# Layer norm's sums by a 128-wide weight of 1/1024, its root over 128 columns, its silus and stores for two granules at a time

## The chip, the cores and the metric

One Trainium2 chip, all 8 cores. The batch has 8 sequences and each core computes one whole sequence, with no exchange between cores. The metric is the device time of the slowest core in microseconds. The kernel before has a median of 1936.03 us in 3 runs (1929.17 to 1940.97).

## The reference

One layer of a hybrid decoder on 2064 positions (16 meta tokens ahead of 2048) of 1024 channels. In short, with `u` the RMS-normalised input:

```python
p = u @ w_in                                   # glu (2 x 1024), q, k, v, two gates
u1 = a * sigmoid(gate)                         # glu halves
y = depthwise causal conv, 31 taps (u1) + dw_b
mu = mean(y); xc = y - mu; var = mean(xc * xc) # over the 1024 channels
y = silu(xc * rsqrt(var + 1e-5) * ln_g + ln_b)
y_conv = y @ w_conv_out
y_attn = stick_breaking_attention(q, k, v) @ w_attn_out
mix = (g_conv * y_conv + g_attn * y_attn) @ w_o
h = h + rms_norm(mix); u = rms_norm(h)
h = h + rms_norm((silu(u @ A) * (u @ B)) @ w_ffn_out)
```

The stick-breaking attention needs, for each head and each query, a running product over the keys of 1 - sigmoid(z); the kernel does it as a scan on VectorE. The change touches only the layer norm and the silu behind it.

## The kernel before

**Units.** The first two thirds of the kernel are ordered by attention. Head pair p (8 of them) and query block i (16 of them) make 128 units; pairs go up and down through the blocks in turn, so the number of keys of a unit rises from 144 to 2064 and falls back. For each unit TensorE makes the scores in chunks (`Z`, L1445 and L1449), ScalarE takes their sigmoid (L1080, into one of three buffers `om`), VectorE scans each of the two heads (`SC`, L1285) and takes differences (`MU`, L1294, into `aw`), a DMA transposes them, and TensorE multiplies with the values (`AV`, L1465). VectorE's and ScalarE's queues are strictly in order.

**Filling.** Everything else of the first two branches is a script of pieces that the planner (`make_plan`, with the functions `conv_script`, `ln_script` and `co_script`) deals out among the units 13 to 117: each piece has a cost (`piece_cost`, `elem_cost`), and the sum of the costs over the sum of keys sets how much is dealt to a unit. First comes the convolution (its output is stored to `y_d`, fp32, channels by positions), then the layer norm mixed with the attention gates (`gt`), then the product with `w_conv_out` (`co`) with the convolution gates (`gc`). The tail (output projection and FFN) follows after all 128 units and is not touched.

**Layer norm.** The 2048 positions are 16 granules G of 128 positions. Channels are on the partitions here (8 chunks of 128), so that the mean over channels is a sum over partitions and chunks. For a granule the steps are, with the planner's names:
- `LL`: GpSimd issues the load of the granule into one of four buffers `yg` (L1003). From the fifth on it waits for the silus of the granule four before it.
- `LC`, `LQ`: ScalarE writes a bf16 copy and the squares to `lnb` (L1189, L1192).
- `ls`: TensorE multiplies each chunk, as the stationary operand, with one column of ones (L1518, 16 matmuls of one column): positions on the partitions, two columns. They lie in one of the PSUM banks 6 and 7, which the gates use too. ScalarE takes them out, divided by 1024 (L1139, `lst`).
- `LP`: GpSimd makes the variance and its root, four operations on one column (L1042, L1044, L962, L964; the last is the power -0.5).
- `LD`: VectorE multiplies the identity with both columns (L1336, L1338, `dg`), and `lb`: TensorE multiplies a matrix of ones with it in fp32 (L1523), which lays mean and root on all partitions (bank 5).
- `E5`: VectorE subtracts the mean and multiplies by the root, on 128x1024 (L1347, L1350). The planner puts this some 1400 keys of scanning behind `lb`.
- `LS`, `LO`: ScalarE takes the silu in 8 instructions of 128 columns (L1199), and issues the store of the granule to `ycs_d` (L1164). Silu and sigmoid need different tables of ScalarE, and each change is a table load.

The steps of neighbouring granules overlap: `LS` of a granule is placed three granules behind its `LC`.

## Time and profile before

| | |
|---|---|
| median of 3 runs | 1936.03 us |
| runs | 1929.17, 1936.03, 1940.97 us |
| span of the profiled execution (slowest core, core 2) | 1920.6 us |
| what the median has beyond that span | 15.4 us |
| spans of the 8 cores | 1897.3 to 1920.6 us |
| TensorE, VectorE, ScalarE, GpSimd busy | 80%, 65%, 39%, 13% |

The device time of the profiled execution itself is not listed apart from its span; the last instruction of a core and the first are 1920.6 us apart on the slowest, and the median of the timed runs is 15.4 us above it. All times of day in this document count from the first instruction of the core. "Busy" leaves out waiting; an engine's idle time is put down to what ended it. TensorE's granted clock is in parts of full speed. The attention units end near 1262 us, and the layer norm's stage, from the unit in which its first copies come near to the first unit behind it, is 651 to 961 us.

### The profile page before, as it was taken

Reading aid. Unit: us, or ns where it says so; the run is one execution under the profiler, and the core shown is the slowest. Engines: PE = TensorE matmul, PEld = TensorE weight load, DVE = VectorE, ACT = ScalarE, POOL = GpSimd, SP = SyncE. Lnnn points to the kernel's source line nnn. Section 1 sums busy time; section 2 is a strip of 40 time slices with the busy share of each in tenths; the row PEclk is TensorE's granted clock in tenths of the full one; section 3 lists DMA queues with packets and bytes.
Section 4 is the critical chain, followed back from the end, with each engine's and each line's share of the span. In section 5 each row is a group of like instructions: output and inputs, shape, how many; then the busy total and the mean of one; then the engine's idle time right before and its main releaser. Section 6 shows DMA issues by size and latency. Waiting matters only on the chain.

```text
span 1920.6 us, 29242 instructions; the slowest of 8 cores (1897.3 to 1920.6 us)
## 1 busy us (share of the span) xinstructions
PE 1527.0 (80%) x10472; PEld 711.3 (37%) x10472; DVE 1247.3 (65%) x913; ACT 741.2 (39%) x1189; POOL 257.5 (13%) x351
## 2 busy tenths in 40 slices
PE   3578996998987874476398686569899989989998
PEld 2334442443453432133234233223334434434443
DVE  3899996899997875778689699946322232232222
ACT  4644443444443467876554344102211121121110
POOL 3211000001001042533300100001110010010000
PEclk9789997999998997678699788777789999999999
DMA  7598989868959897958996968896775342352231
GB/s 164 102 131 102 148 128 133 113 108 113 165 103 141 154 151 131 179 115 151 159 167 141 149 158 188 205 280 201 205 210 142 143 175 97 137 183 99 99 110 44
DMA packets 483262, 279.51 MB, mean 146 GB/s; under 512 B 408736, under 2 KB 445728, under 8 KB 474672
## 3 DMA queue, kind: packets, MB, share of 16 engines
q1 hardware_dynamic: 347872, 192.15, 45.1%
q0 software_dynamic: 99024, 55.06, 21.6%
q10 hardware_dynamic: 36224, 30.42, 6.1%
q8 instruction: 88, 1.44, 0.3%
q14 instruction: 54, 0.44, 0.1%
HBM read 194.20 MB, written 55.57 MB: 130 GB/s over the span
## 4 chain that ended last, share of the span: by engine, by line
PE 53%; DMA 13%; DVE 12%; issue 10%; ACT 5%; SPq 4%; POOL 2%; ACTq 1%; DVEq 0%; POOLq 0%
PE pp L1570 13%; PE pp L1634 8%; PE pp L1617 8%; PE pp L1621 7%; DVE om L1285 5%; PE pp L1509 5%; DVE aw L1294 4%; SPq L871 3%; PE pp L1593 3%; PE pp L1445 3%; DMA aT<-aw 3%; DMA ycs<-ycs_d 2%; DMA h<-x 2%; PE pp L1465 2%; PE pp L1494 2%
## 5 line engine op out<-in xcount | busy, mean ns | idle before, releaser
L1285 DVE TENSOR_TENSOR_SCAN om<-om,ones 128x144 f32<-128x144 f32 (+15 forms) x256 | 618.2, 2445 | 67.9 <-ACT om L1080 67.5
L1080 ACT ACTIVATE om<-pp 128x832 f32<-128x832 f32 (+12 forms) x352 | 294.2, 840 | 465.6 <-PE pp L1445 253.8
L1294 DVE TENSOR_TENSOR aw<-om 128x144 bf16<-128x144 f32 (+15 forms) x256 | 321.3, 1296 | 25.1 <-DMA aT<-aw 25.1
L1396 DVE TENSOR_TENSOR hT<-pp,sl 128x512 bf16<-128x512 f32 x88 | 60.2, 690 | 247.8 <-PE pp L1621 231.2
L1617 PE MATMUL pp<-u2T,wsl 128*128 128x512 bf16 x704 | 180.7, 403 | 28.7 <-DVE hT L1396 24.6
L1621 PE MATMUL pp<-u2T,wsl 128*128 128x512 bf16 x704 | 174.6, 393 | 0.0
L1570 PE MATMUL pp<-uT,wq 128*128 128x512 bf16 (+1 forms) x576 | 139.8, 383 | 41.8 <-ACT uT L1089 14.4
L1249 ACT ACTIVATE sl<-pp 128x512 f32<-128x512 f32 x88 | 52.5, 597 | 278.7 <-PE pp L1617 275.9
L1634 PE MATMUL pp<-wfo,hT 128*128 128x512 bf16 x704 | 152.6, 379 | 4.2 <-DVE hT L1396 4.2
L1465 PE MATMUL pp<-aT,vp 128*64 128x256 bf16 (+1 forms) x1280 | 90.7, 295 | 76.6 <-DMA aT<-aw 76.3
L1570 PE MATMUL pp<-uT,wsl 128*128 128x512 bf16 (+1 forms) x640 | 134.4, 352 | 13.9 <-ACT ys L1146 5.4
L1509 PE MATMUL pp<-ubf,Dg 64*64 64x512 bf16 x1984 | 123.5, 388 | 23.2 <-ACT al L1115 9.8
L1445 PE MATMUL pp<-kp,qp 64*128 64x416 bf16 (+12 forms) x704 | 126.8, 361 | 17.7 <-ACT om L1080 17.5
L1617 PEld LDWEIGHTS pp<-u2T,wsl 128*128 128x128 bf16 x704 | 71.0, 102 | 120.0 <-issue 55.3
L962 POOL TENSOR_SCALAR st<-st 128x1 f32<-128x1 f32 x48 | 18.1, 378 | 683.4 <-ACT sqj L1226 314.6
L1465 PEld LDWEIGHTS pp<-aT,vp 128*64 128x64 bf16 x1280 | 71.2, 121 | 99.8 <-issue 97.4
L1405 DVE SCALAR_TENSOR_TENSOR tmpA<-pp,st,gbcC 128x1024 f32<-128x1024 f32 x16 | 20.5, 1284 | 132.4 <-POOL st L964 132.4
L1621 PEld LDWEIGHTS pp<-u2T,wsl 128*128 128x128 bf16 x704 | 71.2, 101 | 91.0 <-issue 22.8
L1634 PEld LDWEIGHTS pp<-wfo,hT 128*128 128x128 bf16 x704 | 68.6, 98 | 88.2 <-issue 6.1
L1570 PE MATMUL pp<-uT,gaw 128*128 128x512 bf16 x256 | 76.4, 444 | 30.7 <-ACT lst L1139 25.7
L1570 PE MATMUL pp<-ycs,wco 128*128 128x512 bf16 x256 | 71.0, 418 | 31.8 <-DMA ycs<-ycs_d 31.8
L1570 PEld LDWEIGHTS pp<-uT,wq 128*128 128x128 bf16 x576 | 49.8, 102 | 108.6 <-issue 69.9
(109 smaller groups left out, 1694.3 us busy)
## 6 DMA issues: line engine op xcount, KB each, us to landing
wsl<-wffin_bf SPq DMA_DIRECT2D x44, 1024.0 KB, 5.7
gtL<-gt_d SPq DMA_DIRECT2D x32, 512.0 KB, 5.3
wsl<-wo_bf SPq DMA_DIRECT2D x12, 1024.0 KB, 6.2
wffin_bf<-w_ffn_in POOLq DMA_DIRECT2D x22, 512.0 KB, 16.9
xt<-x SPq DMA_DIRECT2D x16, 512.0 KB, 4.9
y_d<-ys ACTq DMA_DIRECT2D x32, 256.0 KB, 4.9
yg<-y_d POOLq DMA_DIRECT2D x16, 512.0 KB, 5.1
gt_d<-sgt ACTq DMA_DIRECT2D x32, 256.0 KB, 3.9
```

Source lines behind the costliest of these rows:

```text
L871: e.dma_start_transpose(out=aT[k % 2][:, 0:i + 2, h, cs:cs + 128], in_=aw[u % 3][:, h, b:E + 112]).then_inc(tr[u % 3], 16)
L1080: e.activation(out=om[s][:, :, b + off:b + off + w], in_=ppv(n % 2)[:, :, 0:w], func=AF.Sigmoid, scale=-0.125).then_inc(om_done, 1)
L1285: e.tensor_tensor_scan(out=keys, data0=keys, data1=ones1[:, 0:1].to_broadcast([128, n]), initial=1.0, op0=ALU.mult, op1=ALU.mult).then_inc ...
L1294: e.tensor_tensor(out=aw[u % 3][:, h, b:E], in0=om[u % 3][:, h, b + 1:E + 1], in1=om[u % 3][:, h, b:E], op=ALU.subtract).then_inc(mu_done, 1)
L1396: e.tensor_tensor(out=hT[:, hc, :], in0=bank(2 * fi + 1)[:, :], in1=sl[fi][:], op=ALU.mult).then_inc(f_dve, 1)
L1445: ins = e.matmul(ppv(n % 2)[:, h, 0:w], qp[p % 2][64 * h:64 * h + 64, 128 * i:128 * i + 128], kp[p % 2][64 * h:64 * h + 64, off:off + w], ...
L1465: ins = e.matmul(bank(4)[64 * h:64 * h + 64, c0:256], vp[p % 2][:, kb, 64 * h:64 * h + 64], aT[k % 2][:, kb, h, c0:256], start=kb == 0, st ...
L1509: ins = e.matmul(bank(6 + half)[64 * tb:64 * tb + 64, :], Dg[64 * half:64 * half + 64, j, :], ubf[c % 2][64 * half:64 * half + 64, t0:t0 + ...
L1570: ins = e.matmul(bank(bb)[:, :n], w[:, kc, ws], src[:, kc, us], start=kc == 0, stop=kc == KC - 1)
L1617: ins = e.matmul(bank(2 * fi)[:, :], wsl5[b][:, kc, fi * 128:(fi + 1) * 128], u2T[g % 2][:, kc, :], start=kc == 0, stop=kc == KC - 1)
L1621: ins = e.matmul(bank(2 * fi + 1)[:, :], wsl5[b][:, kc, 256 + fi * 128:256 + (fi + 1) * 128], u2T[g % 2][:, kc, :], start=kc == 0, stop=kc ...
L1634: ins = e.matmul(pp[pi][:, 512 * s:512 * s + 512], hT[:, hc, 128 * tt:128 * tt + 128], wfo[:, hc, 512 * s:512 * s + 512], start=hc == 0, s ...
```

## The change

The sums over the channels are made by a stationary 128x128 matrix of 1/1024, so that mean and mean square come out on all 128 partitions at once, as 256 columns over 8 matmuls into bank 5. ScalarE squares the mean into `rsd` (128x128), VectorE subtracts it from the mean square and then subtracts the mean from the granule. GpSimd adds epsilon and takes the power -0.5 on 128 columns (two operations on 128x128), and VectorE multiplies the granule by it (`EM`, a step of its own, some 1000 keys of scanning behind `E5`). The steps `LP`, `LD` and `lb` go. The silus are taken for two granules in one instruction (256 columns, 8 instructions for a pair), and the store too, so that `LS` and `LO` come 8 times, not 16. The buffers `yg` are two of two granules. The costs of the planner change: `lb` goes, `LS` costs 1.2 for two granules where it cost 1.0 for one. The sum of all pieces falls by 15.4 of 649.3, so each unit gets a little less. The first load of the layer norm moves from unit 74 to unit 76, the last silu from unit 93 to unit 91.

```diff
@@ ln_script @@
-    for b in range(NG + 3):
-        if 3 <= b:
-            s.append(("LS", b - 3))
...
-        if 2 <= b < NG + 2:
-            s += pieces_of(("lb", b - 2))
...
+    for b in range(NG):
+        s += [("LC", b), ("LQ", b)]
         s += gate()
+        s += pieces_of(("ls", b))
+        if b % 2 == 0:
+            s += gate()
+        if b % 2 == 0 and b:
+            s.append(("LS", b // 2 - 1))
+            s += [("LL", b + k) for k in (2, 3) if b + k < NG]
...
@@ make_plan @@
+    def flushm():
+        plan.append(("EM", pendm.pop(0)[0][1]))
...
+        while pendm and work[0] - pendm[0][1] >= 1000:
+            flushm()
...
+            elif job[0] == "ls":
                 while pend5:
                     flush5()
...
@@ gpsimd @@
-            e.memset(onesb[:], 1.0).then_inc(k_const, 1)
+            e.memset(onesb[:], 1.0 / D).then_inc(k_const, 1)
...
-                    e.tensor_tensor(out=var, in0=mean, in1=mean, op=ALU.mult).then_inc(lp_done, 1)
-                    e.wait_ge(lp_done, 4 * G + 1)
-                    e.tensor_tensor(out=var, in0=lst[:, c + 1:c + 2], in1=var, op=ALU.subtract).then_inc(lp_done, 1)
-                    e.wait_ge(lp_done, 4 * G + 2)
-                    reciprocal_root(var, var, LN_EPS, [128, 1], lp_done, 4 * G + 2)
+                elif kind == "E5" and it[1][0] == "ls":
+                    G = it[1][1]
+                    e.wait_ge(ln_var, G + 1)
+                    reciprocal_root(rsd[G % 2][:], rsd[G % 2][:], LN_EPS, [128, 128], rs_ln, 2 * G)
@@ scalar @@
-                        e.activation(out=lst[:, c:c + 2], in_=bank(bb)[:, 0:2], func=AF.Copy, scale=1.0 / D).then_inc(ev6, 1)
+                        e.activation(out=rsd[job[1] % 2][:], in_=bank(5)[:, 0:128], func=AF.Square).then_inc(ev6, 1)
...
-                        ins = e.activation(out=yst[:, c, :], in_=yg[G % 4][:, c, :], func=AF.Silu,
-                                           scale=ln_g(c), bias=ln_b(c))
+                        ins = e.activation(out=yst[:, c, :].rearrange("p (s n) -> p s n", s=2), in_=yg[G % 2][:, :, c, :],
+                                           func=AF.Silu, scale=ln_g(c), bias=ln_b(c))
@@ vector @@
-                    e.tensor_scalar(out=dg[G % 2][:, 0:128], in0=ident[:], scalar1=lst[:, c:c + 1], scalar2=None,
-                                    op0=ALU.mult).then_inc(ld_dg, 1)
...
+                    e.wait_ge(ev6, ev_n["sq", G])
+                    e.tensor_tensor(out=rsd[G % 2][:], in0=msq, in1=rsd[G % 2][:], op=ALU.subtract).then_inc(ln_var, 1)
+                    e.tensor_tensor(out=ygt, in0=ygt, in1=mean.unsqueeze(1).to_broadcast([128, KC, 128]),
+                                    op=ALU.subtract).then_inc(ev5, 1)
+                elif kind == "EM":
...
+                    e.wait_ge(rs_ln, 2 * G + 2)
+                    e.wait_ge(ev5, ev_n[("ls", G)])
+                    e.tensor_tensor(out=ygt, in0=ygt, in1=rsd[G % 2][:].unsqueeze(1).to_broadcast([128, KC, 128]),
+                                    op=ALU.mult).then_inc(ln_done, 1)
@@ tensor @@
-                        for k in range(2):
-                            e.wait_ge(ln_cp, 2 * G + k + 1)
-                            for c in range(KC):
-                                ins = e.matmul(bank(bb)[:, k:k + 1], lnb[k][:, c, :], onesb[:, 0:1], start=c == 0, stop=c == KC - 1)
...
-                        e.matmul(bank(5)[:, 0:256], onesf[:], dg[G % 2][:], start=True, stop=True).then_inc(f5_mm, 1)
+                        e.wait_ge(ln_cp, 2 * G + 2)
+                        for c in range(KC):
+                            ins = e.matmul(bank(5)[:, 0:256], onesb[:], lnb[:, c].rearrange("p a n -> p (a n)"),
+                                           start=c == 0, stop=c == KC - 1)
```

How it moves VectorE's instructions, at one of the two longest units (2064 keys). In these rows the scan is called SCALAR_TENSOR_TENSOR. Before:

```order
L1285 SCALAR_TENSOR_TENSOR om_58<-om_58,ones_47 128x2064
L1336 TENSOR_SCALAR dg_106<-ident,lst 128x128
L1338 TENSOR_SCALAR dg_106<-ident,lst 128x128
L1347 TENSOR_TENSOR yg_102<-yg_102,pp 128x1024
L1350 TENSOR_TENSOR yg_102<-yg_102,pp 128x1024
L1285 SCALAR_TENSOR_TENSOR om_58<-om_58,ones_47 128x2064
L1336 TENSOR_SCALAR dg_105<-ident,lst 128x128
L1338 TENSOR_SCALAR dg_105<-ident,lst 128x128
L1347 TENSOR_TENSOR yg_99<-yg_99,pp 128x1024
L1350 TENSOR_TENSOR yg_99<-yg_99,pp 128x1024
L1294 TENSOR_TENSOR aw_61<-om_58 128x2064 x2
```

With the change, the same unit:

```order
L1274 SCALAR_TENSOR_TENSOR om_58<-om_58,ones_47 128x2064
L1336 TENSOR_TENSOR yg_100<-yg_100,rsd_54 128x1024
L1328 TENSOR_TENSOR rsd_55<-pp,rsd_55 128x128
L1329 TENSOR_TENSOR yg_100<-yg_100,pp 128x1024
L1274 SCALAR_TENSOR_TENSOR om_58<-om_58,ones_47 128x2064
L1336 TENSOR_TENSOR yg_100<-yg_100,rsd_55 128x1024
L1328 TENSOR_TENSOR rsd_54<-pp,rsd_54 128x128
L1329 TENSOR_TENSOR yg_99<-yg_99,pp 128x1024
L1283 TENSOR_TENSOR aw_61<-om_58 128x2064 x2
```

The variance (L1328) and the subtraction of the mean (L1329) stand ahead of one scan or pair of differences, and the multiplication by the root (L1336) right behind it; the root itself is made on GpSimd in between.

ScalarE's queue, before, for two granules:

```order
L1199 ACTIVATE yst<-yg_100,pvec 128x128 x8
L1189 ACTIVATE lnb_103<-yg_99 128x1024
L1080 ACTIVATE om_57<-pp 128x2x480
L1159 DMA gt_d<-sgt_107 128x512
L1159 DMA gt_d<-sgt_108 128x512
L1164 DMA ycs_d<-yst 1024x1x128
L1139 ACTIVATE lst<-pp 128x2
L1192 ACTIVATE lnb_104<-yg_99 128x1024
L1119 ACTIVATE sgt_107<-pp,pvec 128x512
L1139 ACTIVATE lst<-pp 128x2
L1080 ACTIVATE om_58<-pp 128x2x464
```

With the change, around one pair of granules:

```order
L1128 ACTIVATE rsd_54<-pp 128x128
L1071 ACTIVATE om_57<-pp 128x2x480
L1188 ACTIVATE yst<-yg_99,pvec 128x256 x8
L1071 ACTIVATE om_57<-pp 128x2x480
L1153 DMA ycs_d<-yst 1024x1x256
L1110 ACTIVATE sgt_103<-pp,pvec 128x512
L1178 ACTIVATE lnb<-yg_100 128x8x128
L1181 ACTIVATE lnb<-yg_100 128x8x128
```

The eight silus stand once for a pair, still between two sigmoids of the scores (`om`), so that each group of eight has one table load ahead of it and one behind it.

## Rows read from the trace of the kernel before

**Rows 1.** Page: busy time of the engines; TensorE's granted clock in 40 slices.

```profile
PE 1527.0 (80%) x10472; PEld 711.3 (37%) x10472; DVE 1247.3 (65%) x913; ACT 741.2 (39%) x1189; POOL 257.5 (13%) x351
PEclk9789997999998997678699788777789999999999
```

**Rows 2.** Windows: stretch, length, busy (instructions), clock, DMA; same units twice.

```profile
378.21:589.74 211.53, 180.18 (x1959) 91.80 (x1958) 200.36 (x115) 93.85 (x151) 14.05 (x16) 0.96 0.83 122
651.35:960.61 309.26, 183.33 (x1372) 89.90 (x1370) 231.71 (x158) 212.69 (x343) 115.62 (x108) 0.79 0.89 152
```

**Rows 3.** Waits of VectorE, 651 to 961 us: us in total, times, longest.

```profile
DVE yg L1347 <- PE pp L1523: 30.5, 10, 11.2
DVE om L1285 <- ACT om L1080: 29.9, 10, 7.5
DVE aw L1294 <- DMA aT<-aw: 10.8, 3, 5.5
DVE dg L1336 <- POOL lst L964: 4.7, 3, 1.6
```

**Rows 4.** Groups by line, VectorE: busy us, mean ns | idle before, releaser.

```profile
L1347 DVE TENSOR_TENSOR yg<-yg,pp 128x1024 f32<-128x1024 f32 x16 | 19.4, 1213 | 30.5 <-PE pp L1523 30.5
L1350 DVE TENSOR_TENSOR yg<-yg,pp 128x1024 f32<-128x1024 f32 x16 | 19.5, 1221 | 1.7
L1336 DVE TENSOR_SCALAR dg<-ident,lst 128x128 f32<-128x128 bf16 x16 | 4.6, 290 | 4.7 <-POOL lst L964 4.7
L1338 DVE TENSOR_SCALAR dg<-ident,lst 128x128 f32<-128x128 bf16 x16 | 6.0, 372 | 0.0
```

**Rows 5.** Groups by line and shape, ScalarE; last, one row of the timeline.

```profile
L1199 ACT ACTIVATE yst<-yg,pvec 128x128 bf16<-128x128 f32 x128 | 51.0, 480 | 0.2
L1199 ACT ACT_TABLE_LOAD x16 | 20.5, 1283 | 25.9 <-DMA ycs_d<-yst 14.7 <-DVE yg L1350 11.0
L1080 ACT ACT_TABLE_LOAD x13 | 16.7, 1283 | 0.2
L1119 ACT ACT_TABLE_LOAD x3 | 3.8, 1283 | 0.1
L1139 ACT ACTIVATE lst<-pp 128x2 f32<-128x2 f32 x16 | 2.7, 170 | 0.6 <-ACT sgt L1119 0.6
L1080 ACT ACTIVATE om<-pp 128x832 f32<-128x832 f32 x56 | 47.9, 864 | 56.6 <-PE pp L1445 45.7 <-PE pp L1449 8.7 <-DVE aw L1294 2.1
L1080 ACT ACTIVATE om<-pp 128x960 f32<-128x960 f32 x40 | 38.8, 970 | 46.8 <-PE pp L1445 32.8 <-PE pp L1449 11.2 <-DVE aw L1294 2.8
889.42 3.19 ACT L1199 ACTIVATE yst<-yg,pvec 128x128 bf16<-128x128 f32 x8
```

**Rows 6.** TensorE: two waits, 651 to 961 us, and two groups by line.

```profile
PE pp L1570 <- ACT lst L1139: 39.4, 9, 8.8
PE pp L1523 <- DVE dg L1338: 21.6, 7, 6.1
L1518 PE MATMUL pp<-onesb,lnb 128*128 128x1 bf16 x256 | 9.3, 164 | 28.4 <-ACT sgt L1119 11.2 <-ACT lnb L1189 6.9 <-ACT lst L1139 5.9
L1523 PE MATMUL pp<-dg,onesf 128*128 128x256 f32 x32 | 13.2, 501 | 21.7 <-DVE dg L1338 21.6
```

**Rows 7.** GpSimd: two groups by line, then timeline of one granule's last operations.

```profile
L1042 POOL TENSOR_TENSOR lst<-lst 128x1 f32<-128x1 f32 x16 | 30.0, 1875 | 93.2 <-ACT lst L1139 93.2
L941 POOL TENSOR_SCALAR_AFFINE_SELECT MQ<-MQ 128x128 bf16<-128x128 bf16 x1 | 0.3, 293 | 0.2 <-POOL MQ L939 0.2
749.52 0.19 POOL L1044 TENSOR_TENSOR lst<-lst 128x1 f32<-128x1 f32 x1
749.88 0.22 POOL L962 TENSOR_SCALAR lst<-lst 128x1 f32<-128x1 f32 x1 [0.16 <-POOL lst L1044]
750.25 0.57 POOL L964 TENSOR_TENSOR lst<-lst,nhalf 128x1 f32<-128x1 f32 x1
```

**Rows 8.** Timeline of VectorE and GpSimd near 711 us: start, duration.

```profile
711.39 4.18 DVE L1285 TENSOR_TENSOR_SCAN om<-om,ones 128x1936 f32<-128x1936 f32 x1
711.66 3.89 POOL L1044 TENSOR_TENSOR lst<-lst 128x1 f32<-128x1 f32 x1
715.72 0.31 POOL L962 TENSOR_SCALAR lst<-lst 128x1 f32<-128x1 f32 x1 [0.16 <-POOL lst L1044]
```

More of the change, by code:

```diff
@@ L135, in ln_script @@
         s += gate()
[L136 to L142 removed]
+    for b in range(NG):
+        s += [("LC", b), ("LQ", b)]
         s += gate()
[L144 to L146 removed]
+        s += pieces_of(("ls", b))
+        if b % 2 == 0:
             s += gate()
[L148 to L156 removed]
+        if b % 2 == 0 and b:
+            s.append(("LS", b // 2 - 1))
+            s += [("LL", b + k) for k in (2, 3) if b + k < NG]
+    assert not gates
+    s += [("GW", f) for f in range(3)] + [("GAP",), ("CW", 0), ("CW", 1), ("GW", 3), ("GAP",), ("LS", NG // 2 - 1)]
     return s
@@ L190, in make_plan @@
     plan = []
-    pend6, pend5, pendg, pendc, stores, work = [], [], [], [], [], [0]
+    pend6, pend5, pendg, pendc, pendm, stores, work = [], [], [], [], [], [], [0]
     banks, holder, order = {}, {}, [5, 6, 7]
@@ L230, in flush5 @@
         job = pend5.pop(0)[0]
+        while job in pend6:
+            flush6()
         plan.append(("E5", job))
+        if job[0] == "ls":
+            pendm.append((job, work[0]))
+    def flushm():
+        plan.append(("EM", pendm.pop(0)[0][1]))
     def scanned(u):
         work[0] += nkeys(u)
+        while pendm and work[0] - pendm[0][1] >= 1000:
+            flushm()
         while pend5 and work[0] - pend5[0][1] >= 1400:
@@ L267, in emit @@
         if el[0] == "LS":
-            while any(x[0] == ("lb", el[1]) for x in pend5):
+            while any(x[0] == ("ls", 2 * el[1] + 1) for x in pend5):
                 flush5()
+            while any(x[0] == ("ls", 2 * el[1] + 1) for x in pendm):
+                flushm()
         if el[0] == "XS":
@@ L280, in emit @@
                 use = [5]
-            elif job[0] == "lb":
+            elif job[0] == "ls":
                 while pend5:
                     flush5()
-                while ("ls", job[1]) in pend6:
-                    flush6()
-                plan.append(("LD", job[1]))
+                while any(x[0][1] <= job[1] - 2 for x in pendm):
+                    flushm()
                 use = [5]
@@ L567, in build_program @@
     nhalf = sb("nhalf", [128, 1], F32, 2880)
-    lst = sb("lst", [128, 8], F32, 2912)
-    onesf = sb("onesf", [128, 128], F32, 2944)
+    rsd = [sb("rsd%d" % i, [128, 128], F32, (2944, 212288)[i]) for i in range(2)]
     UT = 3456
@@ L742, in build_program @@
                 e6 += 2 if it[1][0] == "cv" else 1
-                ev_n[it[1]] = e6
-            elif it[0] == "E5" and it[1][0] == "lb":
+                ev_n[("sq", it[1][1]) if it[1][0] == "ls" else it[1]] = e6
+            elif it[0] == "E5" and it[1][0] == "ls":
                 e5 += 1
@@ L1000, in _ @@
                     if G >= 4:
[L1001 removed]
+                        e.wait_ge(silu_done, G // 2 - 1)
                     src = y_d[:, 128 * G:128 * G + 128].rearrange("(c p) n -> p c n", p=128)
[L1003 removed]
+                    e.dma_start(out=yg[G // 2 % 2][:, G % 2], in_=src).then_inc(ld_yg[G % 4], 16)
                 elif kind == "GW":
@@ L1162, in _ @@
                     e.wait_ge(silu_done, G + 1)
-                    c0 = 128 * (G % 4)
-                    e.dma_start(out=ycs_d[G // 4, :, :, c0:c0 + 128], in_=yst[:]).then_inc(st_ycs, 16)
+                    c0 = 256 * (G % 2)
+                    e.dma_start(out=ycs_d[G // 2, :, :, c0:c0 + 256], in_=yst[:]).then_inc(st_ycs, 16)
                 elif kind == "YO":
```

112 lines of the change are left out of this document (37 added, 75 removed).

## The prediction, on record before the changed kernel ran

> **What bounds the kernel now.** I read the page first. Over the whole span TensorE is busy 80% and VectorE 65%, but its clock digits show a trough of 6s and 7s in the middle [rows 1], and that trough is the stage the change is in. So I read that stage by windows and not by shares of the span. The planner's units give a fair ruler: the two windows of [rows 2] hold the same sequence of units (1296 keys up to 2064 and down to 144), once in the convolution's stage, once in the layer norm's. The first takes 211.5 us, the second 309.3 us. In the first, VectorE is busy 200.4 us of 211.5, idle 11.1: scans and differences set the pace there. In the second it is busy 231.7 us and idle 77.6, while ScalarE's busy time goes from 93.9 to 212.7 us, TensorE's stays (180.2 and 183.3) and its clock falls from 0.96 to 0.79. So the layer norm costs 97.8 us over the plain pace: some 31 us are VectorE's own work, and 66.5 us (77.6 - 11.1) are idle VectorE. That idle time is all that better chaining can win.
>
> The waits of VectorE name it [rows 3]: 30.5 us for the fp32 matmul that spreads mean and root, 29.9 us for the sigmoids of the scores, 10.8 us for a transposing DMA, 4.7 us for the root. Each is on the path, as the scans queue behind the waiting instruction, and the scans free the score buffers for ScalarE and TensorE.
>
> **The change, part by part.** The sum is made against the profiled execution's span of 1920.6 us; the median is 15.4 us above it, and I leave that as it is.
>
> 1. VectorE's own work. The two `dg` operations go: 4.6 + 6.0 = 10.6 us [rows 4]. One subtraction on 128x128 comes 16 times; the nearest row is the other 128x128 operation, 0.29 us [rows 4], so 4.6 us (4.2 if it costs 0.26, 6.0 if 0.37). The subtraction and multiplication on 128x1024 stay at 1.21 and 1.22 us. Together **-6.0 us**.
>
> 2. The two waits on the old chain. 30.5 + 4.7 = 35.2 us [rows 3] go with the instructions that waited: **-35.2 us**. What is late next is the new chain into the same place: copies on ScalarE, sums on TensorE, the square on ScalarE, then VectorE. Behind the variance on VectorE stand the scans, so a late square stalls everything. Its cost lies between nothing (TensorE and ScalarE ahead by half a unit) and the 30.5 us of the wait that it replaces. In the new order the variance no longer stands behind a wait for a VectorE product (TensorE waited 21.6 us for `dg` [rows 6]); I take half a us a granule, **+8 us**.
>
> 3. TensorE. Gone are 9.3 + 13.2 us, and the gates' wait of 39.4 us for a bank that the sums held until ScalarE took them out [rows 6], since the sums are in bank 5 now. Added are 128 matmuls of 256 columns: 21 us by the 164 ns of the one-column row, 64 us by the 501 ns of the fp32 row [rows 6]. TensorE has 309.3 - 183.3 = 126 us idle in the stage [rows 2], which hide either; cost **0**. If that cover were gone it would be at most 64 - 22.5 = 42 us.
>
> 4. ScalarE. Silus: 128 of 128 columns, eight in 3.19 us, 0.40 each, become 64 of 256. From 832 to 960 columns an activation grows by 970 - 864 = 106 ns [rows 5], so 128 columns more cost 0.106 us and a silu 0.505 us: 64 x 0.505 = 32.3 against 51.0, -18.7 us. Table loads: 16 to silu and 13 + 3 back [rows 5]; eight groups leave 16 of 32, -16 x 1.283 = -20.5 us. The square on 128x128 is 0.170 + 126 x 0.83 ns = 0.275 us against 0.170, +1.7 us. Together -37.5 of 212.7 us. None of it is on the path by itself; it shortens VectorE's wait for the sigmoids, 29.9 us [rows 3], by between nothing and all. I take half, **-15 us**, since silus stand between score sigmoids in both orders. The silus' own waits (14.7 us for the store, 11.0 for VectorE [rows 5]) also come for 8 groups only; they are inside this term.
>
> 5. The root. On one column a subtraction takes 0.19 us and the power 0.57 [rows 7]: the power itself adds 0.38 us to one column. For 128 columns there is no row. Below: 0.57 us, if the columns come free. Above: 0.19 + 128 x 0.38 = 48.8 us, if every column costs what the first does. A simple 128x128 operation takes 0.293 us [rows 7], 0.1 us above one column, 0.8 ns a column. The 0.38 us must be largely the fill of a long chain, so I stand near the lower row and take some fifteen times 0.8 ns, 12 ns a column: 0.57 + 1.5 = 2.1 us. This is the weakest number here. The chain from the variance is a hand-over of 0.16 [rows 7], the addition 0.29, another 0.16 and 2.1: 2.7 us; the subtraction of the mean covers 1.21 of it. The remaining 1.5 us is not hidden by the scan behind it: a one-column GpSimd operation that starts 0.27 us into a scan of 4.18 us takes 3.89 us, to the scan's end [rows 8], and the mean of L1042 is 1.88 us [rows 7] for what takes 0.19 when free. So what is left of the root is done either ahead of the scan or after it, and both cost VectorE the same, 1.5 us less 0.1 or so of gaps: 16 x 1.4 = **+22 us**. The Trainium skill states the mechanism (SBUF — State Buffer, "Who interferes with whom"): whoever issues first holds the pair of ports that VectorE and GpSimd share for a whole instruction, and the other blocks fully. The trace agrees with the blocking side; that a scan would wait for a running root is not shown by a row here. Without such a rule the scan would cover the whole remainder and the sum would be 22 us lower.
>
> 6. Queues. GpSimd has the root's two operations a granule in place of four, of which the first alone took 30.0 us in all with its blocked time [rows 7]; behind the root there stand loads of granules and gate weights, and at 2.5 us each they are not late. SP has nothing of the change. Stores to `ycs_d` are 8, of twice the size. The planner gives the other stages 2.4% less a unit; in the convolution's stage VectorE has the pace, so that is **0**, a gain of a few us at most.
>
> Sum: -6.0 - 35.2 + 8 - 15 + 22 = -26 us. **Forecast: 1910 us.**
>
> **Rivals.** (a) *The root is nearly free*, under 0.9 us, hidden by the subtraction: the 22 us go, 1888 us. For it: the 0.8 ns a column of the simple operation. Against: the power costs three times the subtraction on one column. By the Trainium skill (GPSIMD Engine Reference, "Performance versus the Vector engine") an element of a two-input operation takes about 2.6 cycles at 1.2 GHz; an estimate from that page is 0.28 us for 128 columns, so a root of 0.85 us; no row here shows it for the power.
>
> (b) *The gain is given back.* The sums now wait for bank 5 until VectorE has subtracted the previous mean, so TensorE is tied to VectorE's place; the new wait for the square is as long as the old 30.5 us and the wait for sigmoids stays: -6.0 - 35.2 + 30.5 + 22 = +11, 1947 us. For it: both engines' queues are in order, and two granules fall in one unit at the peak. Against: ScalarE has 37.5 us less.
>
> (c) *The root is slow*, and becomes the stage's bound at the multiplication by it, on VectorE in front of the scans. All other waits of VectorE then vanish (-6 - 35.2 - 29.9 = -71 us), and each us of root left over costs 16. It decides from 71 / 16 = 4.4 us left over, a power of 5.1 us (36 ns a column), and is past 1% slower from 6.3 us. At 10 us: 16 x 9.3 - 71 = +78, 2014 us. For it: the upper row, 48.8 us, is far away. Against: nothing but the size of a loop's fill.
>
> **Chances.** A measurement of this kernel tells about 1% (19 us) from no change. Forecast 0.40 (of it 0.32 faster by over 1%, 0.08 within); (a) 0.12; (b) 0.21; (c) 0.27. So faster 0.44, same 0.29, slower 0.27. The range starts at 1882, a little below (a), and takes in (b) and (c) up to a power of 8 us (16 x 7.3 - 71 = +46, 1982): 1882 to 1985. Left out are slower roots, some 0.15, and below, 0.05.
>
> **What would show it.** Right: the power on 128x128 near 2 us; the stage between the same units near 283 us in place of 309; 8 table loads at the silus and 64 silus of half a us; no GpSimd wait of VectorE beyond 1.5 us a granule; ScalarE near 175 us in the stage. Wrong: a power of over 5 us and scans or multiplications that follow it by the same; waits of VectorE for the square of tens of us; a clock of TensorE that stays at 0.79 with the waits of TensorE moved to VectorE's subtraction. A saving outside 651 to 961 us would contradict step 6.

## The result, and the profile after

The changed kernel takes **2205.84 us** (median of 4 runs, 2198.9 to 2306.79) against 1932.6 us for the kernel before, run beside it. The ratio is 1.1402, 95% interval 1.1337 to 1.1467: 14% slower, where 1910 us was forecast and the range ended at 1985. In this and all later comparisons runs in which the cores of one die ran at a lower clock are left out of the ratio; where most runs of a kernel were of that kind, the undisturbed times are listed.

The page of the changed kernel: busy time of the engines, TensorE's granted clock and GpSimd's busy share in 40 slices, and the chain of waits by line (its first entries).

```profile
PE 1527.4 (69%) x10312; PEld 705.8 (32%) x10312; DVE 1242.8 (56%) x897; ACT 704.3 (32%) x1109; POOL 526.6 (24%) x318
POOL 3211010000000579888866001000011101010000
PEclk9789979999898755656765898977788998999999
PE 44%; POOL 14%; issue 12%; DVE 11%; DMA 11%; ACT 3%; SPq 3%; ACTq 1%; DVEq 0%; POOLq 0%
```

Beside [rows 1], TensorE and VectorE have the same work (1527 and 1243 us) and ScalarE has 37 us less. Only GpSimd has more, 526.6 us for 257.5. In nine slices in the middle it is busy five to nine tenths, and there the clock digits are 5 to 7. It holds 14% of the chain, some 309 us. In the profile before, VectorE waited 4.7 us for it in this stage [rows 3].

The window of the layer norm's stage, between the same units as the second row of [rows 2]:

```profile
664.38:1242.55 578.17, 203.44 (x1350) 95.55 (x1348) 227.76 (x141) 177.61 (x267) 384.16 (x75) 0.66 0.48 82
```

The stage takes 578.2 us in place of 309.3, which is +268.9 us; the rest of the kernel moves little (the stage begins 13 us later than before, and from its end to the end of attention it is 303.5 us against 301.4). VectorE's own work is 3.9 us less (227.8 against 231.7), so its idle time has grown by 272.8 us, to 350.4. The waits of VectorE in that window say for what (us in total, times, longest):

```profile
DVE yg L1336 <- POOL rsd L961: 281.0, 16, 21.4
DVE om L1274 <- ACT om L1071: 30.5, 6, 21.6
DVE rsd L1328 <- ACT rsd L1128: 20.8, 4, 10.8
DVE aw L1283 <- DMA aT<-aw: 15.8, 3, 11.5
```

One wait is new and outweighs all else: 16 times 17.6 us for the power on GpSimd, 281 us in all. The instructions on the root's tile, shortest/median/longest in ns, first and last start:

```profile
L1128 ACT ACTIVATE rsd<-pp x16: 266/276/302, 746.0 to 1170.8; 128x128 f32<-128x128 f32 x16
L1328 DVE TENSOR_TENSOR rsd<-pp,rsd x16: 264/283/293, 746.4 to 1178.8; 128x128 f32<-128x128 f32 x16
L959 POOL TENSOR_SCALAR rsd<-rsd x16: 527/535/2424, 747.1 to 1179.3; 128x128 f32<-128x128 f32 x16
L961 POOL TENSOR_TENSOR rsd<-rsd,nhalf x16: 20741/20751/24631, 747.8 to 1180.0; 128x128 f32<-128x128 f32 x16
```

The power takes **20.75 us** on 128x128, where the prediction put 2.1. The square (0.276) and the subtraction (0.283) are what was forecast. ScalarE, by line and shape (busy us, mean ns | idle before):

```profile
L1188 ACT ACTIVATE yst<-yg,pvec 128x256 bf16<-128x256 f32 x64 | 32.3, 587 | 0.1
L1188 ACT ACT_TABLE_LOAD x8 | 10.3, 1283 | 135.7 <-DVE yg L1336 135.7
L1071 ACT ACT_TABLE_LOAD x8 | 10.3, 1283 | 0.9 <-PE pp L1431 0.8
L1128 ACT ACTIVATE rsd<-pp 128x128 f32<-128x128 f32 x16 | 4.4, 275 | 35.1 <-PE pp L1503 35.1
```

The silus took 32.3 us and the table loads are 8 and 8, as worked out beforehand; but the silus now wait 135.7 us for the multiplication, that is for the power at one remove.

GpSimd also issues the loads of the granules, and they stand in its queue behind the powers: silus of a pair end at 862 us, and the loads that could follow are issued at 880, when the power has ended. ScalarE's copies wait for them, and TensorE's sums wait for VectorE to subtract the mean before (two waits of the changed kernel between 664 and 1243 us; last, the wait for the loads in the kernel before, 651 to 961 us):

```profile
ACT lnb L1178 <- DMA yg<-y_d: 69.5, 6, 17.3
PE pp L1503 <- DVE yg L1329: 110.5, 7, 25.5
ACT lnb L1189 <- DMA yg<-y_d: 3.3, 1, 3.3
```

One granule, from the timeline (start, duration; VectorE, then GpSimd):

```profile
856.73 0.28 DVE L1328 TENSOR_TENSOR rsd<-pp,rsd 128x128 f32<-128x128 f32 x1
856.93 1.21 DVE L1329 TENSOR_TENSOR yg<-yg,pp 128x1024 f32<-128x1024 f32 x1
858.06 4.58 DVE L1283 TENSOR_TENSOR aw<-om 128x2064 bf16<-128x2064 f32 x2
878.78 1.23 DVE L1336 TENSOR_TENSOR yg<-yg,rsd 128x1024 f32<-128x1024 f32 x1 [16.14 <-POOL rsd L961]
...
857.18 0.54 POOL L959 TENSOR_SCALAR rsd<-rsd 128x128 f32<-128x128 f32 x1 [1.76 <-DVE rsd L1328]
857.86 20.75 POOL L961 TENSOR_TENSOR rsd<-rsd,nhalf 128x128 f32<-128x128 f32 x1
```

From the end of the mean's subtraction (858.14) to the multiplication (878.78) are 20.6 us. Two differences, 4.5 us, fill part of it, and VectorE stands still for 16.1 us with the next scan queued behind the multiplication. While it stands, the other two engines wait as well: ScalarE for the multiplication and the loads, TensorE for VectorE to free bank 5 and, a further 92.4 us, for ScalarE's squares of the granule. TensorE is busy 203 of 578 us here, and its granted clock in this stage is 0.66 where it was 0.79.

**Scans beside a power.** In the same timeline the two differences took 4.58 us (2.3 us each, as in the kernel before) although the power had begun 0.2 us before them. Seven scans of this trace start 0.19 to 0.20 us behind the start of a power, and one power starts right behind a scan. One of the seven, and then the other order (start, duration):

```profile
890.25 20.75 POOL L961 TENSOR_TENSOR rsd<-rsd,nhalf 128x128 f32<-128x128 f32 x1
890.45 4.51 DVE L1274 TENSOR_TENSOR_SCAN om<-om,ones 128x2064 f32<-128x2064 f32 x1
...
747.70 4.18 DVE L1274 TENSOR_TENSOR_SCAN om<-om,ones 128x1936 f32<-128x1936 f32 x1
747.82 24.63 POOL L961 TENSOR_TENSOR rsd<-rsd,nhalf 128x128 f32<-128x128 f32 x1
```

The scan that started 0.20 us into a power took 4.51 us, against a mean of 4.448 us in the kernel before: it was not held, and none of the other six took over 0.1 us more than alone. The power that started 0.12 us behind a scan took 3.9 us longer than the others, to within 0.2 us of what was left of the scan: it was held, as the small operation of [rows 8] was. The first power of e2_root32 below is a second case: it starts 0.10 us behind a scan and takes 9.33 us where 5.45 is usual.

### The profile page after: what moved, and what is told of

The parts are those of the page before. It is cut to its first block, busy times and chain, and to the rows that moved or that the text cites. A ratio compares the mean times of both kernels' runs of the same rounds, so it can differ in the third digit from the quotient of the medians.

```text
span 2206.8 us, 28683 instructions; the slowest of 8 cores (2172.7 to 2206.8 us)
## 1 busy us (share of the span) xinstructions
PE 1527.4 (69%) x10312; PEld 705.8 (32%) x10312; DVE 1242.8 (56%) x897; ACT 704.3 (32%) x1109; POOL 526.6 (24%) x318
## 4 chain that ended last, share of the span: by engine, by line
PE 44%; POOL 14%; issue 12%; DVE 11%; DMA 11%; ACT 3%; SPq 3%; ACTq 1%; DVEq 0%; POOLq 0%
POOL rsd L961 13%; PE pp L1552 11%; PE pp L1616 7%; PE pp L1599 7%; PE pp L1603 6%; DVE om L1274 6%; PE pp L1495 5%; DVE aw L1283 3%; PE pp L1575 3%; SPq L869 3%; PE pp L1431 2%; DMA ycs<-ycs_d 2%; DMA h<-x 2%; DMA aT<-aw 2%; PE pp L1451 1%
## 5 line engine op out<-in xcount | busy, mean ns | idle before, releaser
L961 POOL TENSOR_TENSOR rsd<-rsd,nhalf 128x128 f32<-128x128 f32 x16 | 335.9, 20991 | 2.4
L1336 DVE TENSOR_TENSOR yg<-yg,rsd 128x1024 f32<-128x1024 f32 x16 | 19.6, 1226 | 281.0 <-POOL rsd L961 281.0
L1503 PE MATMUL pp<-lnb,onesb 128*128 128x256 bf16 x128 | 25.7, 369 | 202.9 <-DVE yg L1329 110.5
L1495 PE MATMUL pp<-ubf,Dg 64*64 64x512 bf16 x1984 | 127.8, 397 | 26.4 <-ACT al L1106 16.1
```

The lines of the kernel that those rows point to most:

```text
L961: e.tensor_tensor(out=tile, in0=tile, in1=nhalf[:shape[0], 0:1].to_broadcast(shape), op=ALU.pow).then_inc(signal, 1)
L1495: ins = e.matmul(bank(6 + half)[64 * tb:64 * tb + 64, :], Dg[64 * half:64 * half + 64, j, :], ubf[c % 2][64 * half:64 * half + 64, t0:t0 + ...
```

## The experiments

**The power's price without the rest of the change (e3_before_wide).** The kernel before, whose power reads the same one column and writes it to 128; the rest of the computation is as before.

```diff
-reciprocal_root(var, var, LN_EPS, [128, 1], lp_done, 4 * G + 2)
+e.tensor_scalar(out=var, in0=var, scalar1=LN_EPS, ...)
+e.tensor_tensor(out=wide[:], in0=var.to_broadcast([128, 128]), in1=nhalf..., op=ALU.pow)
```

> One part alone: the kernel before, with its power of -0.5 written to 128 columns (the one column read 128 times) in place of one; the next operations read column 0. Theory R: GpSimd then has about 22 us a granule, 16 x 22 = 352 us, where the granules of before were passed in about 233 us; the time rises by 120 to 270 us, to 2050 to 2200. Rival (what made the changed kernel slow lies in its other parts): under 20 us more than before.

Measured: 2118.94 us, ratio 1.0994 (1.096 to 1.1029). The power's tile, and the wait for it:

```profile
L1051 POOL TENSOR_TENSOR wide<-lst,nhalf x16: 20746/20756/22767, 718.6 to 1103.9; 128x128 f32<-128x128 f32 x16
```

```profile
DVE dg L1341 <- POOL wide L1051: 184.4, 13, 21.8
```

The same 20.75 us in another program, with other data around it, and the kernel before loses 10% by it alone. The price belongs to the operation.

**The complete change with its power on one column (e1_root1).** GpSimd takes the power of column 0 of the variance only; the other columns are multiplied by the bare variance plus epsilon. All else is the changed kernel.

```diff
-reciprocal_root(rsd[G % 2][:], rsd[G % 2][:], LN_EPS, [128, 128], rs_ln, 2 * G)
+e.tensor_scalar(out=rsd[G % 2][:], ..., op0=ALU.add)
+e.tensor_tensor(out=rsd[G % 2][:, 0:1], in0=rsd[G % 2][:, 0:1], in1=nhalf..., op=ALU.pow)
```

> The changed kernel with the power taken on column 0 only; the addition of epsilon stays on 128 columns. The other 127 columns are multiplied by the variance and not by its root, so the output is not the reference's; every other instruction is that of the change. Theory R (all of the loss is the wide power, 20.75 us each in the changed kernel): the wait of VectorE's multiplication for the root, 281.0 us, falls to under 10 us, and what is left is what the other steps of the prediction gave, about 1932.6 - 48 = 1885 us. Rival T (the rest of the change costs too, by the tie of TensorE to VectorE over bank 5 and the wait for the square): the root's wait goes just so, but the time stays within 1% of before, 1925 to 1950 us.

Measured: undisturbed 1950.37 and 1952.01 us, ratio 1.0131 (1.0094 to 1.0167). Nine tenths of the loss are gone (0.0131 left of 0.1402), so the power is the cause of that part. But this kernel has a root of 0.57 us, less than the forecast allowed for, and is still 1.3% slower than the kernel before: something else is wrong too. Its stage, and VectorE's waits in it:

```profile
665.80:991.20 325.40, 192.50 (x1350) 92.87 (x1348) 226.45 (x142) 177.06 (x267) 59.53 (x75) 0.81 0.94 145
```

```profile
DVE rsd L1330 <- ACT rsd L1130: 45.2, 9, 11.7
DVE om L1276 <- ACT om L1073: 28.6, 10, 14.0
DVE aw L1285 <- DMA aT<-aw: 20.3, 4, 13.2
DVE yg L1338 <- POOL rsd L1039: 4.9, 3, 3.9
```

The stage is 325 us, not the 261 that the prediction's other steps sum to (309.3 - 48). ScalarE is down to 177 us as forecast, and yet the wait for the sigmoids is what it was (28.6 against 29.9), and the wait for the square (45.2) is longer than the old one that went.

**Width (e2_root32).** The same with the power on 32 columns in place of 1 (columns 32 to 127 lack the root).

```diff
-in0=rsd[G % 2][:, 0:1], in1=nhalf[:, 0:1].to_broadcast([128, 1]), op=ALU.pow
+in0=rsd[G % 2][:, 0:32], in1=nhalf[:, 0:1].to_broadcast([128, 32]), op=ALU.pow
```

> As the run with one column, with the power on the first 32 columns (the other 96 are left without root). If the power costs 0.57 us and 0.159 us for each further column (from 20.75 us at 128 and 0.57 at 1), it takes 5.5 us here. Theory O (a running power and a scan run side by side, as the trace of the changed kernel seems to show): the chain of 6.2 us is hidden by the subtraction (1.2 us) and the scan or differences behind it (2 to 4.6 us), so the time is 10 to 30 us above the run with one column. Theory X (the prediction's step 5: power and scan exclude each other, and what is left of it is paid in full): 16 x 5.0 = 80 us above the run with one column.

Measured: undisturbed 1978.55 and 1983.35 us, 30 us above the one-column kernel. The power's tile, and VectorE's wait for it from 600 to 1260 us:

```profile
L1039 POOL TENSOR_TENSOR rsd<-rsd,nhalf x16: 5439/5448/9332, 724.4 to 966.0; 128x32 f32<-128x32 f32 x16
```

```profile
DVE yg L1338 <- POOL rsd L1039: 37.0, 16, 6.1
```

Three widths are now on record: 0.57 us for 1 column, 5.448 for 32, 20.751 for 128. From the first to the second it is (5.448 - 0.567) / 31 = 157 ns a column, from the second to the third 159. No economy comes with width: each column costs the same, and of the first one's 0.57 us all but 0.16 is start. If scans and powers excluded each other, 16 times 4.9 us = 78 us would have come on top; it was 30, and the wait for the power grew by 32.1. So the scan does cover part of a power. The cores bear it out: over the eight cores of the profiled execution the stage takes 356.0 us in the mean, 33 us more than with one column (322.6).

**Moving the multiplication back (e8_em_late).** The complete change; the planner puts the multiplication 4000 keys of scanning behind the subtraction, where it is 1000 in the change.

```diff
-        while pendm and work[0] - pendm[0][1] >= 1000:
+        while pendm and work[0] - pendm[0][1] >= 4000:
```

> The changed kernel, complete, with the multiplication by the root placed 4000 keys of scanning behind the subtraction and not 1000. Theory G (a power runs beside scans without holding them, only the wait in VectorE's queue makes it dear, until GpSimd itself is full with 16 x 21.5 = 344 us): the spacing of the powers falls from 29 us on average towards 22, and the time from 2204 to between 2080 and 2150 us. Theory X (what VectorE does while a power runs is held up by it): no gain, 2190 us or more.

Measured: 2165.35 us, ratio 1.1215 (1.1155 to 1.1276): (1.1402 - 1.1215) x 1932.6 = 36 us better, between the two expectations. The wait for the power falls from 281.0 to 190.4 us, and the wait for the square rises from 20.8 to 55.6 (both in the trace between 600 and 1260 us): with two buffers for the root the next square waits until the multiplication is done, and 16 powers of 21 us are a queue of 336 us on GpSimd by themselves. Hiding cannot rescue a power of this size: that queue alone is longer than the whole stage of the kernel before, 309 us.

**The dealing (e5_before_redeal, e6_root1_gaps).** The planner's sum of costs fell by 15.4 with the change, and every unit was dealt less. First, the kernel before with the planner's sum lowered by 15.4 and nothing else:

```diff
-    todo = sum(elem_cost(el) for el in script)
+    todo = sum(elem_cost(el) for el in script) - 15.4
```

> The kernel before with nothing changed but the sum from which the planner deals pieces to units, 15.4 lower (the pieces themselves cost what they did), so that the convolution's pieces fall on the units where the changed kernel has them; what is then left over of the script comes later. The profile of the changed kernel reaches unit 73 at 664 us and that of the kernel before at 651 us, with no layer norm so far. Theory D (the dealing makes these 13 us): unit 73 is reached at 661 to 668 us here too, and the time is 10 to 20 us above before, about 1943 us. Rival (chance of a single profile, or another core): unit 73 at 651 to 655 us, time within 5 us of before.

Measured: 1957.33 us, ratio 1.014 (1.0079 to 1.0202). The planner's arithmetic alone costs 1.4%. The loss lies outside the stage: that takes 303.5 us, but it begins 12 us later and the units behind it take 333.1 in place of 301.4, since the last pieces of the layer norm are pushed there (the last silu starts at 999 us, in the kernel before at 946). This isn't quite the dealing of the change. Here the pieces keep their costs, so that some are left over at the end; in the change sum and pieces fell together, and the units behind its stage take 303.5 us.

Then the other way round: the one-column kernel with an empty piece of cost 0.9625 behind each granule's sums, 15.4 in all, so that the sum is again 649.3 and the granules are spread as before:

```diff
-        s += pieces_of(("ls", b))
+        s += pieces_of(("ls", b)) + [("GAS",)]
```

> The run with the power on one column, with an empty planner cost of 0.9625 behind the sums of each granule (15.4 in all), so that the convolution is dealt as in the kernel before and the layer norm's steps are spread over two units more. The output leaves out the root of 127 columns, as there. Theory D: unit 73 again at about 652 us, the time 10 to 25 us under the 1951 us of the run with one column, 1926 to 1941. Rival: the layer norm's own waits (45 us for the square on ScalarE) decide and the time stays at 1945 to 1957.

Measured: 1896.23 us, ratio 0.9826 (0.9771 to 0.988), which is (1.0131 - 0.9826) x 1927 = 59 us less than without the empty pieces. Stage and VectorE's waits in it:

```profile
662.10:926.18 264.08, 171.43 (x1195) 86.03 (x1210) 225.63 (x142) 175.26 (x263) 60.30 (x76) 0.84 1.00 171
```

```profile
DVE rsd L1330 <- ACT rsd L1130: 15.8, 5, 5.0
DVE om L1276 <- ACT om L1073: 10.6, 4, 4.9
DVE aw L1285 <- DMA aT<-aw: 10.0, 4, 4.7
DVE yg L1338 <- POOL rsd L1039: 1.9, 2, 1.3
```

The gain is in the stage: 264.1 us against 325.4. It is not one wait that has gone; those for the square, the sigmoids and the transposing DMA fall together by 57.7 us (94.1 to 36.4). VectorE's work is the same. TensorE has some 150 matmuls and 21 us less in the same units: with the empty pieces less other filling comes between the granules.

These are the slowest cores of one execution each; the other cores show the same, between the same units. With the empty pieces the stage takes 256.9 to 272.2 us on the eight cores (mean 262.4), without them 313.1 to 330.0 (322.6), in the kernel before 303.6 to 317.8 (310.8). The gain is far beyond that spread. Part of it is given back behind the stage, where the units up to the end of attention take 314.0 us in the mean, against 302.7 without the pieces and 297.4 in the kernel before. My expectation for this run (1926 to 1941) assumed that the dealing's price lay ahead of the stage. It does not: the eight cores of this one execution reach the stage between 645.9 and 662.1 us, those of the kernel before between 643.4 and 657.1, and the means are 4.6 us apart.

**The dealing in the complete change (e9_after_gaps).** The same empty pieces, with the power on 128 columns.

> The changed kernel, complete and with its wide power, with the empty planner cost of 0.9625 behind the sums of each granule, so that the convolution is dealt as before. Theory G (16 powers in a chain set the stage; how the pieces are dealt hardly matters beside them): 2190 to 2215 us, as the change alone. Rival (the dealing costs about 55 us here as it did with the narrow power, 1951 against 1896): 2140 to 2160.

Measured: ratio 1.1185 (1.1114 to 1.1256), 42 us better than the change, with 19 us of uncertainty. VectorE's wait for the power is what it was (279.2 us), that for the square is 5.5 and not 20.8. The dealing cost the change some 40 of its 273 us, and over the eight cores the stage is 40 us shorter (means 532.9 and 572.7).

**The same empty pieces in the kernel before (e12_before_gaps).** 15.4 more of cost there.

> The kernel before with an empty cost of 0.9625 behind each granule's sums: the layer norm is spread thinner (last silu in unit 95 and not 93) and the convolution thicker. Theory S (a thinner layer norm is what the run with the empty costs gained by, since its steps wait on each other in order): 1905 to 1918 us. Theory D (what counts is on which units the convolution's and the last stage's pieces fall, and before had good ones): 1925 to 1945.

Measured: 1946.63 us, ratio 1.006 (1.0034 to 1.0086). More room is no gain for the whole kernel: of the three sums tried that of the kernel before is the best (+1.4% with 15.4 less, +0.6% with 15.4 more). Inside the stage the wider spread did help here too. In the mean of the eight cores it takes 292.2 us in place of 310.8, but it begins 16 us later and the units behind it take 23 us more.

**Pairing the silus (e4_pair, e11_pair_gaps, e7_root1_single).** The kernel before with silus and stores for two granules (its old mean and root chain stays); the same with empty pieces that restore the sum of costs; and the one-column kernel with silus and stores for each granule again.

```diff
-                        ins = e.activation(out=yst[:, c, :], in_=yg[G % 4][:, c, :], func=AF.Silu, ...)
+                        ins = e.activation(out=yst[:, c, :].rearrange("p (s n) -> p s n", s=2), in_=yg[G % 2][:, :, c, :], ...)
```

> The other part alone: the kernel before with its sums, its narrow root and its spreading matmul, but with silus of 256 columns and stores for two granules at a time, 8 groups instead of 16 (the spreading matmul comes one granule behind the sums instead of two, one buffer for its operand). By the prediction's step 4 ScalarE is freed of 18.7 + 20.5 = 39 us, and VectorE's waits for sigmoids fall by some 15 us: about 1915 us. Rival: the shorter distance of the chain and the later loads give it back, 1930 us or more.

> The kernel before with silus, stores and loads for two granules, as in the run of that part alone, with an empty cost of 0.2625 a granule that restores the sum of the planner's costs to that of before (649.3). Theory D: the pairing alone was 0.7% slower since the pieces fell on other units; restored, it is 10 to 25 us faster than there, 1912 to 1928. Rival: the later loads and the chain that is one granule shorter cost it, and it stays at 1932 to 1942.

> The run with the power on one column, with the pairing undone: silus of 128 columns, store and loads for one granule at a time, as before, 16 groups (the root of 127 columns is left out as there). By the prediction's step 4 ScalarE gets 39 us more work and the time rises, by some 15 us, to 1965. Theory P (the pair's block of 6.6 us on ScalarE and loads that wait for two granules' silus cost as much as the table loads save): the time stays within 8 us of the run with one column, or falls.

Measured: pairing alone 1.0066 (1.0024 to 1.0108), with the sum restored 1.0011 (0.998 to 1.0042). It takes 16 table loads out (16 are left in the stage, 8 to silu and 8 back) and no gain is seen. The second of these, VectorE's waits from 600 to 1260 us:

```profile
DVE cob L1328 <- ACT cob L1132: 43.7, 12, 21.7
DVE om L1284 <- ACT om L1079: 42.7, 18, 12.4
DVE dg L1335 <- POOL lst L963: 41.8, 13, 9.8
```

The wait for the sigmoids is 42.7 us, in the kernel before 45.7 over the same stretch. The wait for the old one-column root is 41.8 us where it was 4.7, while that for the spreading matmul behind it fell from 30.5 to 4.2; the two together are 46.0 us for 35.2. In this kernel the chain from the sums to the root is planned one granule shorter, so that two silus can be taken at once. So this pair of runs doesn't give pairing's price by itself. The third does, in the new chain: undoing the pairing gives 1.0169 (1.0108 to 1.0231) against 1.0131 (1.0094 to 1.0167), 7 us with an uncertainty of 14. In the new chain pairing lies between a loss of 7 and a gain of 21 us, and the forecast's 15 is neither shown nor excluded. One execution of each points to a gain: over the eight cores the stage takes 331.8 to 343.1 us without the pairing and 313.1 to 330.0 with it, 13.6 us apart in the mean.

**The change with its root elsewhere (e10_sqrt).** The complete computation. ScalarE takes the square root of the variances of two granules together, with epsilon as its bias; VectorE takes the reciprocal in front of the multiplication; four buffers for the root, and the empty pieces of before.

```diff
-                elif kind == "E5" and it[1][0] == "ls":
-                    reciprocal_root(rsd[G % 2][:], rsd[G % 2][:], LN_EPS, [128, 128], rs_ln, 2 * G)
+                elif kind == "RT":
+                    for r in (2 * it[1], 2 * it[1] + 1):
+                        e.activation(out=rsd[r % 4][:], in_=rsd[r % 4][:], func=AF.Sqrt, bias=epsb[:, 0:1])
...
+                    e.reciprocal(out=rsd[G % 4][:], in_=rsd[G % 4][:])
```

> The changed kernel with that empty planner cost and without GpSimd's root: ScalarE takes the square root of the variances of two granules at a time (128x128 each, epsilon as bias; two more table loads a pair, 8 x (2 x 1.28 + 0.56) = 25 us of ScalarE), VectorE the reciprocal (16 x 0.3 = 5 us) right ahead of the multiplication; four buffers for the variance. The computation is complete. If the wide root was all that stood against the change once it is dealt like before, this is 1896 us (power on one column, same dealing) plus 5 us of VectorE plus up to 20 of waits of VectorE for ScalarE's roots: 1900 to 1920, faster than before (1925). Rival: ScalarE, in order, must wait for VectorE's variance and the wait takes all: 1930 or more.

Measured: **1916.51 us**, ratio **0.9916** (0.9885 to 0.9947). This version beats both kernels, the one before by 0.8%. It has no power on GpSimd in this stage, and the power on 128 columns with the same dealing (e9_after_gaps) stands at 1.1185. Its root's tile, stage, and VectorE's largest waits in it:

```profile
L1186 ACT ACTIVATE rsd<-rsd,epsb x16: 384/394/403, 715.3 to 914.6; 128x128 f32<-128x128 f32 x16
L1340 DVE RECIPROCAL rsd<-rsd x16: 924/944/947, 718.9 to 919.4; 128x128 f32<-128x128 f32 x16
```

```profile
660.85:949.68 288.83, 175.60 (x1212) 87.99 (x1210) 240.42 (x157) 200.62 (x295) 38.45 (x44) 0.81 0.89 158
```

```profile
DVE rsd L1333 <- ACT rsd L1129: 24.8, 6, 10.3
DVE aw L1288 <- DMA aT<-aw: 10.1, 2, 7.8
DVE om L1279 <- ACT om L1072: 8.5, 4, 2.8
```

The reciprocal takes 0.94 us where I had expected 0.3, 15 us in all, and a group of square roots needs a table of its own, so that the table loads in the stage are 32 again. Both lie in VectorE's and ScalarE's busy time (240.4 and 200.6, against 225.6 and 175.3 in the one-column kernel with gaps). The stage is 24.7 us longer than that one's, and 20.5 shorter than before.

## Why the prediction was wrong, by its steps

**Step 5 failed, and with it the forecast.** The term of the sum was +22 us; VectorE waited 281.0 us. What was mis-sized is above all the power: on 128 columns it costs 20.75 us and not 2.1. I had 0.38 us for what the power adds on the first column and an upper row of 48.8 us, and took 12 ns a column, since the cost of a simple operation's first column is mostly its start and I read the power's the same way. Widths of 1, 32 and 128 show 157 and 159 ns a column. So there is a start, but 0.16 us of the 0.38 come again with every column. The measured value is 0.43 of the upper bound and ten times the value chosen. With bounds of 0.57 and 48.8 us, and a price of 16 us of kernel for each us of root, the case with a power of over 5 us had to have most of the chance, and the range had to follow it to its end; it was given 0.27, and the range stopped at a power of 8 us. The measured time lies in the 0.15 that was left out above it. By the estimate from the Trainium skill (GPSIMD Engine Reference, "Performance versus the Vector engine", 2.6 cycles an element, 0.28 us for 128 columns) the power would cost 0.57 + 0.28 = 0.85 us; the measurement is 24 times that, and it decides. The epsilon addition beside it, a simple operation, took 0.535 us, where the sum had 0.29.

**Step 5's second part also fell**, in the other direction. It said that no scan covers a root. For a power that has begun, the trace shows a scan of 4.51 us and differences of 4.58 us beside it, and e2_root32 lost 30 us where exclusion would make it 78. The rule of the Trainium skill that I had named (SBUF — State Buffer, "Who interferes with whom": who issues first holds the shared ports, the other blocks fully) holds here for a scan that came first, 24.63 against 20.75 us, and not for a power that came first. That softened the loss: 16 powers and additions are 16 x (20.75 + 0.54) = 341 us, and 281 were waited for.

**Rival (c) named the mechanism and its place.** Its formula with the measured power, the addition at 0.54 and the subtraction's cover gives 16 x 20.4 - 71 = +255 us; +273 were measured. The agreement is partly luck, as it hides two errors that offset each other: the scans do cover some 45 us of it (16 x 20.4 = 326 against 281), and "all other waits of VectorE then vanish" is wrong, since 67 us of other waits are left (30.5, 20.8 and 15.8).

**Step 6 failed.** It put the dealing at nothing. It costs 59 us with a cheap root (e1_root1 against e6_root1_gaps) and some 42 us in the complete change; a related shift costs the kernel before 1.4%. Its own test, a saving outside the stage, was the wrong one: in the changed kernel it is a loss, inside the stage. What stands in fewer units (76 to 91 for 74 to 93) leaves less scanning per granule to hide the chain from the copies to the square, and puts more of TensorE's other work between its steps. Why it is as much as 59 us is shown only in that three waits of VectorE fall together; which of them pulls the others isn't separated. The step also said of the loads behind the root in GpSimd's queue that they are not late. Behind powers of 20.75 us they are: ScalarE's copies wait 69.5 us for them, against 3.3 in the kernel before and 13.7 with the power on one column. How much of that reaches VectorE isn't separated either.

**Step 2** (+8 us for the wait for the square): 20.8 us in the changed kernel, 45.2 with the power on one column, 15.8 there with the dealing restored. With the dealing restored it falls in both kernels (to 5.5 in the complete change). The waits that were to go (35.2 us) did go. Rival (b) had this wait at 30.5 us, and its tie of TensorE to VectorE through bank 5 is there: in the changed kernel TensorE waits 110.5 us for the subtraction of the mean, seven waits of up to 25.5 us. With the one-column root it waits 24.2 us for the subtraction of the mean in order to write the next sums, and 3.9 us with the dealing restored. TensorE's two largest waits in e1_root1, 660 to 992 us:

```profile
PE pp L1505 <- ACT lnb L1183: 34.9, 7, 8.9
PE pp L1505 <- DVE yg L1331: 24.2, 5, 6.5
```

**Step 1** held: VectorE's work in the stage is 227.8 and 226.5 us, forecast 225.7. **Step 3** held in size (the matmuls took 25.7 us, between 21 and 64) and no wait shows that their length cost anything. **Step 4** held in size: 37.5 us less of ScalarE was forecast, 35.1 came. Its 15 us on the path are neither shown nor excluded. The wait for the sigmoids in the stage is 33.7 us with the silus single (e7_root1_single), 28.6 with them in pairs (e1_root1) and 10.6 with the dealing restored (e6_root1_gaps): most of its fall came with the dealing. The wait for the square goes the same way, 65.5, 45.2 and 15.8.

**The sum without steps 5 and 6** is -48 us in the stage; with a cheap root and the dealing restored the stage is 264.1 us, 45.2 less than before. That the sums agree so well is partly luck, since terms were off either way: the wait for the square is 15.8 us and not 8, the wait for the sigmoids fell by 19.3 us and not 15. The kernel as a whole gained 29 to 34 us by it: in the mean of the eight cores the stage is 48 us shorter, begins 4.6 us later, and the units behind it take 16.6 us more.

## What to carry to other kernels

Never carry the price of a power (or any operation that isn't an addition or a multiplication) from one column to many by the slope of a simple operation: take the first column's marginal cost for every column as the bound until a row shows less (here it was 2.4 times too high, and the slope that was chosen thirteen times too low). Where the bounds are a factor of eighty apart and each microsecond counts sixteen times, let the upper bound set the range and, if it can be done, measure that one operation first. A kernel whose order comes from a table of costs is changed by every cost that is removed; restore the sum with empty pieces before judging an edit, or the edit is measured together with a new order, and look behind the stage too for what the pieces push there. A broadcast layout that saves a hand-over multiplies the work of everything that came after the reduction by 128, which costs little for a subtraction (0.28 us on VectorE), 0.94 us for a reciprocal and 20.75 us for a power on GpSimd. A long operation also delays whatever its engine has to issue behind it, here the loads of the next granules.

## What the runs showed of the hardware that I had not expected

- A power on GpSimd, fp32 on 128 partitions: 0.567 us for 1 column, 5.448 for 32, 20.751 for 128; 157 to 159 ns a column, in three programs.
- A running power doesn't hold back VectorE: a scan on 128x2064 beside it took 4.51 us (mean before 4.448), two differences 4.58 us. A power that started 0.12 us behind a scan of 4.18 us took 24.63 us; in e8_em_late powers during which VectorE runs a scan and several more operations took 21.33. The holding goes one way here.
- VectorE's reciprocal on 128x128 fp32 takes 0.944 us, 3.3 times the subtraction of the same size (0.284). ScalarE's square root of the same tile takes 0.394 us, its square 0.276.
